# A hybrid decoder layer on eight cores: one activation table set and halved sums at the end, sample transposes one slot later, one weight low part per turn of the mix

## The chip, the cores and the metric

The kernel runs on all 8 cores of one Trainium2 chip. Each core works on its own 128 prompt rows and its own sample sequence of 4 rows, and no core sends anything to another. A core has five engines with instruction streams of their own: PE (TensorE, matrix products; its weight loads appear as PEld), DVE (VectorE), ACT (ScalarE), POOL (GpSimd) and SP (SyncE, which here issues the weight transfers). They meet at semaphores that the program sets and waits for by hand.

The metric is the time of the slowest core in microseconds. The kernel before took 1426.26 us as the median of 3 runs (1357.58 to 1486.35); the profiled execution took 1356.06 us.

## The reference

One layer of a decoder, in float32, for a prompt of 1024 rows and for 8 sample sequences of 4 rows with 1024 cached positions each; the model width D is 1024 and the feed-forward width 2816.

```python
x = layer_norm(ALPHA * x + 0.5 * swiglu_half(x, w_ff1_up, w_ff1_down), ln1_g, ln1_b)
q, k, v, conv_in, gates = split(x @ w_in)
# A: z = q.k/sqrt(d) + b_sb ; a = exp(log_sigmoid(z) + reverse_cumsum(log_sigmoid(-z))) ; o_a = a @ v
y_a = stick_breaking(q, [k_past, k], [v_past, v]) @ w_proj_a
y_b = conv_module(conv_in) @ w_proj_b          # GLU, causal depthwise conv of 31, layer norm, silu
mix = (sigmoid(g_a) * y_a + sigmoid(g_b) * y_b) @ w_out
x = layer_norm(ALPHA * x + mix, ln2_g, ln2_b)
x = layer_norm(ALPHA * x + 0.5 * swiglu_half(x, w_ff2_up, w_ff2_down), ln3_g, ln3_b)
```

Keys and values of the past come from pages of 128 positions, found through a page table; the past keys and values of the prompt are computed by every core for all the rows it can see.

## The kernel before, in words

**Layout.** Features lie on the 128 partitions and rows along the free axis. A core's own columns are 132 (128 prompt rows, 4 sample rows); "half" below is 4 of the 8 blocks of 128 features, so 4 x 132 = 528 columns. A product in float32 accuracy is made of three in a rounded form: weights and activations are split into a high part (a CAST by ACT) and a low part (raw minus high, by POOL or DVE), and PE adds high x high, high x low and low x high.

**Weight tiles.** All weights are cut into tiles of 128 x 1024 (512 KB), numbered in the order of use in the list `STREAM`. Tile n is loaded by SP into a raw buffer (`load_tile`), ACT makes its high part (`high_act`, L411), POOL or DVE its low part (`low_part`, L416), and PE counts it off (`w_used`) when its last product is done. From the keys of the far blocks on, all low parts are DVE's. There are 3 raw buffers and 4 pairs of high and low, from the tile after `W_PA` on 5 and 8. So the load of tile n waits for the low part of tile n-5 there, and the high part of tile n for PE's use of tile n-8. How far ACT and DVE have come is written out by hand: `highs_to(act, end)` and `lows_dve(dve, end)` make every part up to `end` that isn't made yet, at that place in the engine's stream.

**Stages in time.** Feed-forward 1 for the own and near blocks; feed-forward 1 for the five far blocks, in 44 "slots" (`SLOTS`), each a half product of PE (`upb_pe`, L460, 48 matmuls) with a piece of other work behind it (projections, conv, sample attention, near attention), and after each group of 4 slots the down product (L777); far keys, values and attention; the mix; feed-forward 2; the last layer norm.

**The sample attention** has its own slots. At `CHAIN_SLOT` (24) scores of 64 rows x 1028 keys go through POOL and ACT, at slot 25 through DVE (max, L1241; scan, L1243; subtraction, L1246) and ACT's last Exp (L1216). At slot 26 PE turns the result with 9 transposes (L1168, L1170), and ACT copies it to `sat`. From `VALUE_SLOT` (27) on, PE multiplies new values (L1187) and two pages a slot (L1199); pages come in three buffers by GpSimd's indirect transfers (L1262), each waiting until the page before it in its buffer is used. At slot 31 ACT waits for the last page's product.

**The mix** (`mix_pe`, `mix_act`, `mix_dve`). PE multiplies the 8 tiles of `w_proj_a`, numbers `W_PA`+0 to +7 (tiles 0 to 7 below), then the 8 tiles of `w_out`, tiles 8 to 15; feed-forward 2 begins with tile 16. For each m of the first 8, DVE makes a *turn*: it adds the two halves of PE's sum (L481), gates it (L1922), adds the other branch (L1924), ACT rounds it (L1894 in the kernel before), and DVE makes the low part `mx` of block m-1 (L1914). Among these stand the weights' low parts: three in the first turn, two in the next two, then one. PE's first two products with `w_out` take blocks 0 to 6 of both tiles before block 7 (L1875, L1877), and each block waits for its `mx` low part. For each of the 8 products with `w_out` DVE adds the halves, then `x1o` (L1934), and from m = 1 on makes one weight low part behind it; one more follows the loop, so that two stand between the last `x1o` and the centring (L508). The second layer norm follows: mean on PE (L494), centring, squares on ACT (L521), variance on PE (L501), Ln and Exp (L525, L527), scaling (L515) and shifting (L532).

**Feed-forward 2** (`ff2_pe`, `ff2_act`, `ff2_dve`). For each of 22 blocks j: two up products into the banks 0 and 1 (L473, L475), which DVE must have emptied for j-1 (`g_sum`, `u_sum`), and one down product for 8 output blocks, of which 0 to 5 lie in banks of their own as two halves (L1972, L1974) and 6 and 7 as one sum (L1978). DVE's stream for a j is: reduce, low part, reduce, low part, product (L2032), low part, `hx` low (L2036); ACT's is Silu (L1998), high parts, `hx` high (L2003), high part(s).

**The end.** After the last down product DVE adds `acc2` and the blocks 6 and 7 (L2040), reduces the halves of the blocks 0 to 5 in one instruction (L2042) and adds them (L2045); then the third layer norm as above, with eight scalings on DVE (L515), eight shifts on ACT (L532) and an output transfer after each four (L2013). ACT's functions lie in table sets; a function of another set than the loaded one has an ACT_TABLE_LOAD ahead of it.

## Time and profile before

| what | us |
|---|---|
| median of 3 runs (lowest, highest) | 1426.26 (1357.58, 1486.35) |
| profiled execution | 1356.06 |
| its span, first to last instruction, slowest core (core 2) | 1354.2 |
| spans of the 8 cores | 1349.5 to 1354.2 |
| PE busy | 1312.1 (97%) |
| PE's share of the chain that ended last | 88% |
| DVE busy, ACT busy, POOL busy | 755.2, 588.0, 345.3 |
| bytes moved | 171.80 MB, mean 127 GB/s |

The page gives each engine's busy time and, in slices of 33.9 us, how busy it was; the chain that ended last goes back from the last instruction to whatever released it. PE's slices are at 9 tenths almost throughout. The exceptions are the first one (waiting for the first tiles) and those from 1150 us on and at the end, where the granted clock of PE (PEclk) has its only 7s too. DMA is at 7 to 8 tenths in the mix and in feed-forward 2. All times in the text are microseconds from the start of the span unless a stretch is named.

### The profile page before, as it was taken

Reading aid. Unit: us, or ns where it says so; the run is one execution under the profiler, and the core shown is the slowest. Engines: PE = TensorE matmul, PEld = TensorE weight load, DVE = VectorE, ACT = ScalarE, POOL = GpSimd, SP = SyncE. Lnnn points to the kernel's source line nnn. Section 1 sums busy time; section 2 is a strip of 40 time slices with the busy share of each in tenths; the row PEclk is TensorE's granted clock in tenths of the full one; section 3 lists DMA queues with packets and bytes.
Section 4 is the critical chain, followed back from the end, with each engine's and each line's share of the span. In section 5 each row is a group of like instructions: output and inputs, shape, how many; then the busy total and the mean of one; then the engine's idle time right before and its main releaser. Section 6 shows DMA issues by size and latency. Waiting matters only on the chain.

```text
span 1354.2 us, 22415 instructions; the slowest of 8 cores (1349.5 to 1354.2 us)
## 1 busy us (share of the span) xinstructions
PE 1312.1 (97%) x9157; PEld 1273.6 (94%) x9157; DVE 755.2 (56%) x1261; ACT 588.0 (43%) x843; POOL 345.3 (26%) x174
## 2 busy tenths in 40 slices
PE   6999999999999999999999999999989999899996
PEld 6999999999999999999999889898979999789996
DVE  3223222224685767858532313687687774877773
ACT  5333432324452534425233223654465555455563
POOL 3555555656002020100335342332600000000000
PEclk9999999999999999999999999999999999799998
DMA  7543443432442543525644232221213022748880
GB/s 214 172 157 109 137 128 110 132 103 78 132 139 91 165 133 113 161 87 164 145 163 136 88 125 63 78 66 44 79 54 103 32 63 96 246 144 276 267 264 18
DMA packets 52062, 171.80 MB, mean 127 GB/s; under 512 B 7924, under 2 KB 10612, under 8 KB 51960
## 3 DMA queue, kind: packets, MB, share of 16 engines
q1 hardware_dynamic: 46592, 158.82, 37.7%
q0 software_dynamic: 2304, 8.39, 1.9%
q10 hardware_dynamic: 3064, 3.16, 1.2%
...
q14 instruction: 29, 0.24, 0.1%
...
## 4 chain that ended last, share of the span: by engine, by line
PE 88%; DVE 6%; issue 2%; ACT 2%; DMA 1%; SPq 0%; DVEq 0%; ACTq 0%
PE ps L460 37%; PE ps L777 10%; PE ps L473 9%; PE ps L583 7%; PE ps L1646 3%; PE ps L475 3%; PE ps L923 3%; PE ps L1637 3%; PE ps L1972 2%; PE ps L1978 1%; DMA raw<-in_w_tiles 1%; PE ps L1441 1%; DVE wl L416 1%; PE ps L562 1%; PE ps L1708 1%
## 5 line engine op out<-in xcount | busy, mean ns | idle before, releaser
L416 POOL TENSOR_TENSOR wl<-raw,wh 128x1024 fp32r<-128x1024 f32 x123 | 298.8, 2444 | 575.8 <-ACT wh L411 575.5
L411 ACT CAST wh<-raw 128x1024 fp32r<-128x1024 f32 x236 | 244.0, 1046 | 374.8 <-PE ps L460 130.8
L460 PE MATMUL ps<-xb,wh 128*128 128x320 f32 x1408 | 267.3, 311 | 0.0
L460 PEld LDWEIGHTS ps<-xb,wh 128*128 128x128 f32 x1408 | 221.5, 189 | 4.7 <-issue 4.0
L460 PE MATMUL ps<-xa,wh 128*128 128x388 f32 x800 | 206.8, 340 | 0.0
L416 DVE TENSOR_TENSOR wl<-raw,wh 128x1024 fp32r<-128x1024 f32 x113 | 137.1, 1221 | 54.1 <-ACT wh L411 53.8
L460 PE MATMUL ps<-xb,wl 128*128 128x320 f32 x704 | 161.0, 310 | 0.0
L460 PEld LDWEIGHTS ps<-xa,wh 128*128 128x128 f32 x800 | 146.0, 188 | 0.0
L460 PE MATMUL ps<-xa,wl 128*128 128x388 f32 x400 | 135.9, 340 | 0.0
L854 DVE TENSOR_TENSOR acc_b<-acc_b,ps 128x640 f32<-128x640 f32 x80 | 65.6, 821 | 99.3 <-PE ps L777 99.3
L460 PEld LDWEIGHTS ps<-xb,wl 128*128 128x128 f32 x704 | 118.4, 189 | 0.0
L777 PE MATMUL ps<-ghb,wh 128*128 128x320 f32 x320 | 99.3, 310 | 0.5 <-DVE acc_b L854 0.5
L777 PE MATMUL ps<-ghb,wl 128*128 128x320 f32 x320 | 98.8, 309 | 0.0
L777 PE MATMUL ps<-glb,wh 128*128 128x320 f32 x320 | 98.8, 309 | 0.0
L649 DVE SCALAR_TENSOR_TENSOR tma<-tma,ps 128x388 f32<-128x388 f32 x22 | 12.3, 558 | 151.8 <-PE ps L460 146.8
L1008 DVE SCALAR_TENSOR_TENSOR taps<-glu,wdw,taps 128x162 f32<-128x162 f32 x224 | 83.5, 447 | 0.0
L473 PE MATMUL ps<-xa,wh 128*128 128x264 f32 (+1 forms) x320 | 79.2, 338 | 0.0
L460 PEld LDWEIGHTS ps<-xa,wl 128*128 128x128 f32 x400 | 75.1, 188 | 0.0
L475 PE MATMUL ps<-xa,wl 128*128 128x132 f32 (+1 forms) x320 | 73.7, 230 | 0.0
L835 DVE SCALAR_TENSOR_TENSOR tmb<-tmb,ps 128x640 f32<-128x640 f32 x22 | 18.1, 821 | 94.8 <-PE ps L460 94.7
L629 DVE TENSOR_TENSOR acc_a<-acc_a,ps 128x388 f32<-128x388 f32 x88 | 48.0, 557 | 30.9 <-PE ps L583 30.9
L777 PEld LDWEIGHTS ps<-ghb,wh 128*128 128x128 f32 x320 | 60.2, 188 | 1.8 <-issue 1.0
...
## 6 DMA issues: line engine op xcount, KB each, us to landing
raw<-in_w_tiles SPq DMA_DIRECT2D x262, 512.0 KB, 4.2
raw_more<-in_w_tiles SPq DMA_DIRECT2D x32, 512.0 KB, 5.3
...
```

What stands on the lines that cost most here:

```text
L411: act.copy(high(n), raw_tile(n)).then_inc(S["w_high"], 1)
L416: eng.tensor_tensor(low(n), raw_tile(n), high(n).bitcast(F32), ALU.subtract) \
L460: mm = pe.matmul(out, w(n, kb * P, (kb + 1) * P), x[:, part, kb, cols], start=(kb == 0 and k == 0), stop=(kb == KB - 1 and k == 2))
L473: pe.matmul(out.rearrange("p (h n) -> p h n", h=2), high(n, kb * P, (kb + 1) * P), both, start=(kb == 0), stop=False, skip_group_check=True)
L475: mm = pe.matmul(out[:, 0:width], low(n, kb * P, (kb + 1) * P), both[:, 0, :], start=False, stop=(kb == KB - 1), skip_group_check=True)
L583: mm = pe.matmul(ps[:, 4 + d % 4, 0:TA], w(n + k, d * P, (d + 1) * P), x[:, 2 * (g % 2) + k, :], start=(k == 0 and i == 0), stop=(k == 1 a ...
L629: dve.tensor_tensor(acc_a[:, d, :], acc_a[:, d, :], ps[:, 4 + d % 4, 0:TA], ALU.add) \
L777: mm = pe.matmul(ps[:, 2 * (d % 2) + c, 0:CH], w(n + k, d * P, (d + 1) * P), x[:, (2 * g + k) % 3, BOTH[c]], start=(k == 0 and i == 0), st ...
L854: dve.tensor_tensor(duo(acc_b[:, d, :]), duo(acc_b[:, d, :]), pset(d % 2), ALU.add) \
L923: mm = pe.matmul(ps[0:n, bank, 0:2 * P], xa[:, x, kb, cols], w(tile, off, off + 2 * P), start=(kb == 0 and k == 0), stop=(kb == KB - 1 and ...
L1008: dve.scalar_tensor_tensor(out=dst, in0=src, scalar=wdw[:, i, j:j + 1], in1=dst, op0=ALU.mult, op1=ALU.add).then_inc(S["tap_done"], 1)
L1637: mm = pe.matmul(ps[:, bank, 0:CH], w(tile, kb * P, (kb + 1) * P), xb[:, x, kb, BOTH[part]], start=(kb == 0 and k == 0), stop=(kb == KB - ...
```

## The change

It does four things, without changing what is computed.

1. `VALUE_SLOT` is 28 instead of 27, and the transposes of the sample attention with ACT's two copies stand in slot 27 instead of 26. The page loads that go with `VALUE_SLOT` move along.
2. In the mix each of DVE's eight turns makes one weight low part, ahead of `mx` low, where there were three, two, two and then one. Behind each product with `w_out` one more is made from the first on (two there), none behind the eighth, and two after the centring; so at the start of feed-forward 2 DVE has made tiles up to 20 instead of 23, and ACT's high parts up to 21 instead of 23. The rest falls into j = 0 of feed-forward 2.
3. The last down product takes the output blocks in the order 6, 7, 0 to 5 and signals after block 2; DVE reduces and adds the blocks 0 to 2, then 3 to 5, and PE's sum for the mean waits for them in three groups.
4. At the end the table set that holds Ln and Exp is loaded ahead of the squares; the scaling by the inverse deviation is two instructions over four blocks each, and the weight of the layer norm goes into ACT's instruction as its scale, beside the bias.

```diff
--- before.py
+++ after.py
@@ -52,7 +52,7 @@
 NORM_SLOT = 20
 PAGE_SLOT = 20
 CHAIN_SLOT = 24
-VALUE_SLOT = 27
+VALUE_SLOT = 28
 PAIR_SLOT = 32
 PB_SLOTS, PB_LATE = (35, 36, 43), 6
 PB_EARLY = len(PB_SLOTS)
@@ -1160,7 +1160,7 @@
                                        pg[:, page_slot(page), e * P:(e + 1) * P], start=(e == 0), stop=(e == KB - 1))
                         if e == KB - 1:
                             mm.then_inc(S["s_scores"], 1)
-            if s == CHAIN_SLOT + 2:
+            if s == CHAIN_SLOT + 3:
                 pe.wait_ge(S["s_a"], 1)
                 pe.wait_ge(S["s_z"], 3)
                 pe.wait_ge(S["ln_log"], 1)
@@ -1214,7 +1214,7 @@
             elif s == CHAIN_SLOT + 1:
                 act.wait_ge(S["s_log"], 1)
                 act.activation(es[:, :], es[:, :], ACT.Exp).then_inc(S["s_a"], 1)
-            elif s == CHAIN_SLOT + 2:
+            elif s == CHAIN_SLOT + 3:
                 act.wait_ge(S["s_turned"], 1)
                 act.copy(sat[:, 0:PAGES, :], ps[:, 6, :].rearrange("p (k r) -> p k r", k=PAGES)).then_inc(S["s_at"], 1)
                 act.copy(sat[0:DQ, PAGES, :], ps[0:DQ, 7, 0:SROWS]).then_inc(S["s_at"], 1)
@@ -1888,12 +1888,12 @@
         def mix_act(act):
             highs_to(act, W_PA + 1)
             hi_part(act, ax, cy, "b_o", KB, slice(KB - 2, KB))
-            highs_to(act, W_OUT)
+            highs_to(act, W_PA + 4)
             for m in range(KB):
+                highs_to(act, W_PA + m + 5)
                 act.wait_ge(S["mix_done"], m + 1)
                 act.copy(mx[:, m, 0, :], mixr[:, m, :]).then_inc(S["mix_hi"], 1)
-                highs_to(act, W_OUT + m + 1)
-            highs_to(act, W_FF2 + KB)
+            highs_to(act, W_FF2 + 6)
             ln_act_square(act, 1, x1o, lsq)
             ln_act_rstd(act, 1, 7, tlog[:, 0, :], tlog[:, 1, :])
             for kb in range(KB):
@@ -1922,11 +1922,10 @@
                 dve.tensor_tensor(mixr[:, m, :], sig_a[:, m, :], tsum[:, t % 2, :], ALU.mult).then_inc(S["mix_a"], 1)
                 dve.wait_ge(S["mix_a"], t + 1)
                 dve.tensor_tensor(mixr[:, m, :], mixr[:, m, :], sig_b[:, m, :], ALU.add).then_inc(S["mix_done"], 1)
+                lows_dve(dve, W_PA + m + 4)
                 if m:
                     mix_low(m - 1)
-                lows_dve(dve, W_PA + RING + min(2 * m + 2, m + 4))
             mix_low(KB - 1)
-            lows_dve(dve, W_OUT + KB)
             dve.wait_ge(S["x1_back"], 16)
             for m in range(KB):
                 t = KB + m
@@ -1934,10 +1933,10 @@
                 dve.scalar_tensor_tensor(out=x1o[:, m, :], in0=x1o[:, m, :], scalar=ALPHA, in1=tsum[:, t % 2, :],
                                          op0=ALU.mult, op1=ALU.add).then_inc(S["res_done"], 1)
                 dve.sem_inc(S["mix_a"], 1)
-                if m:
-                    lows_dve(dve, W_FF2 + m)
-            lows_dve(dve, W_FF2 + KB)
+                if m < KB - 1:
+                    lows_dve(dve, W_OUT + m + 5)
             ln_dve_centre(dve, 1, x1o, 6)
+            lows_dve(dve, W_FF2 + 5)
             for kb in range(KB + 1):
                 if kb < KB:
                     ln_dve_scale(dve, 1, x1o, tlog[:, 1, :], kb)
@@ -1964,7 +1963,8 @@
                 tile_ready(pe, n)
                 pe.wait_ge(S["h_lo"], j + 1)
 
-                for d in range(KB):
+                last = j == FT - 1
+                for d in (6, 7, 0, 1, 2, 3, 4, 5) if last else range(KB):
                     bank = 2 + d % 6
                     if d < 6:
                         out = ps[:, bank, 0:2 * NQ]
@@ -1977,6 +1977,8 @@
                         for k, (w, x) in enumerate(((high, 0), (high, 1), (low, 0))):
                             mm = pe.matmul(ps[:, bank, 2 * NQ:3 * NQ], w(n, d * P, (d + 1) * P), hx[:, j % 3, x, :],
                                            start=False, stop=(j == FT - 1 and k == 2), skip_group_check=True)
+                    if last and d == 2:
+                        mm.then_inc(S["down_out"], 1)
                 mm.then_inc(S["w_used"], 1)
 
             up(0)
@@ -1986,7 +1988,7 @@
                     up(j + 2)
                 down(j)
             keep_warm(pe, 2, 0)
-            ln_pe(pe, 2, acc2, 0, "y_sum", [3] * 6 + [1] * 2)
+            ln_pe(pe, 2, acc2, 0, "y_sum", [3] * 3 + [5] * 3 + [1] * 2)
             keep_warm(pe, 1, 1)
             ln_pe_var(pe, 2, 1, lsq)
 
@@ -2004,11 +2006,14 @@
                 highs_to(act, PLACE["f2", j, 1] + KB + 1)
                 if j >= 2:
                     highs_to(act, PLACE["d2", j - 2] + KB + 1)
+            nc.scalar.preload_act_table_set("natural_log_exp_and_others")
             ln_act_square(act, 2, acc2, lsq)
             ln_act_rstd(act, 2, 1, tlog[:, 0, :], tlog[:, 1, :])
             for h, half in enumerate(HALVES):
+                act.wait_ge(S["ln_scaled"], KB + 2 + h)
                 for kb in range(half.start, half.stop):
-                    ln_act_shift(act, 2, acc2, x1o[:, kb, :], kb, "ln_aff")
+                    act.activation(x1o[:, kb, :], acc2[:, kb, :], ACT.Identity, bias=lnp[:, 7, kb:kb + 1],
+                                   scale=lnp[:, 6, kb:kb + 1]).then_inc(S["ln_aff"], 1)
                 act.wait_ge(S["ln_aff"], KB + half.stop)
                 act.dma_start(O["y_t"][:, half, :], x1o[:, half, :]).then_inc(S["y_saved"], 16)
 
@@ -2035,19 +2040,26 @@
                 dve.wait_ge(S["h_hi"], j + 1)
                 dve.tensor_tensor(hx[:, j % 3, 1, :], h, hx[:, j % 3, 0, :].bitcast(F32), ALU.subtract) \
                     .then_inc(S["h_lo"], 1)
-            dve.wait_ge(S["w_used"], W_END)
+            dve.wait_ge(S["down_out"], (KB - 1) * (2 * FG - 1) + 2 * KB)
             dve.wait_ge(S["acc2_done"], KB)
             dve.scalar_tensor_tensor(out=acc2[:, 6:8, :], in0=acc2[:, 6:8, :], scalar=ALPHA, in1=ps[:, 2:4, 2 * NQ:3 * NQ],
                                      op0=ALU.mult, op1=ALU.add).then_inc(S["y_sum"], 1)
-            dve.tensor_reduce(hbuf[:, 0:6, :], ps[:, 2:8, 0:2 * NQ].rearrange("p d (h n) -> p d n h", h=2),
-                              mybir.AxisListType.X, ALU.add).then_inc(S["y_sum"], 1)
-            dve.wait_ge(S["y_sum"], 2)
-            dve.scalar_tensor_tensor(out=acc2[:, 0:6, :], in0=acc2[:, 0:6, :], scalar=ALPHA, in1=hbuf[:, 0:6, :],
-                                     op0=ALU.mult, op1=ALU.add).then_inc(S["y_sum"], 1)
-            dve.wait_ge(S["y_sum"], 3)
+            for n, d in enumerate((0, 3)):
+                if d:
+                    dve.wait_ge(S["w_used"], W_END)
+                dve.tensor_reduce(hbuf[:, d:d + 3, :],
+                                  ps[:, 2 + d:5 + d, 0:2 * NQ].rearrange("p d (h n) -> p d n h", h=2),
+                                  mybir.AxisListType.X, ALU.add).then_inc(S["y_sum"], 1)
+                dve.wait_ge(S["y_sum"], 2 * n + 2)
+                dve.scalar_tensor_tensor(out=acc2[:, d:d + 3, :], in0=acc2[:, d:d + 3, :], scalar=ALPHA,
+                                         in1=hbuf[:, d:d + 3, :], op0=ALU.mult, op1=ALU.add).then_inc(S["y_sum"], 1)
+            dve.wait_ge(S["y_sum"], 5)
             ln_dve_centre(dve, 2, acc2, 0)
-            for kb in range(KB):
-                ln_dve_scale(dve, 2, acc2, tlog[:, 1, :], kb)
+            dve.wait_ge(S["ln_rstd"], 3)
+            dve.wait_ge(S["ln_sq"], 5)
+            for h, half in enumerate(HALVES):
+                dve.tensor_tensor(acc2[:, half, :], acc2[:, half, :],
+                                  tlog[:, 1, :].unsqueeze(1).broadcast_to([P, KB // 2, NQ]), ALU.mult).then_inc(S["ln_scaled"], 1)
 
 
 
```

How this moves the instructions is shown at three places. The first is DVE in the mix, its first three turns; `wl` is a weight's low part, `tsum` the sum of the halves, `mx` the low part that PE waits for. Before:

```order
L481 TENSOR_REDUCE tsum<-ps 128x132
L1922 TENSOR_TENSOR mixr<-sig_a,tsum 128x132
L1924 TENSOR_TENSOR mixr<-mixr,sig_b 128x132
L416 TENSOR_TENSOR wl_more<-raw_more,wh_more 128x1024
L416 TENSOR_TENSOR wl<-raw_more,wh 128x1024
L416 TENSOR_TENSOR wl<-raw,wh 128x1024
L481 TENSOR_REDUCE tsum<-ps 128x132
L1922 TENSOR_TENSOR mixr<-sig_a,tsum 128x132
L1924 TENSOR_TENSOR mixr<-mixr,sig_b 128x132
L1914 TENSOR_TENSOR mx<-mixr,mx 128x132
L416 TENSOR_TENSOR wl<-raw,wh 128x1024 x2
L481 TENSOR_REDUCE tsum<-ps 128x132
```

and with the change:

```order
L481 TENSOR_REDUCE tsum<-ps 128x132
L1922 TENSOR_TENSOR mixr<-sig_a,tsum 128x132
L1924 TENSOR_TENSOR mixr<-mixr,sig_b 128x132
L416 TENSOR_TENSOR wl_more<-raw_more,wh_more 128x1024
L481 TENSOR_REDUCE tsum<-ps 128x132
L1922 TENSOR_TENSOR mixr<-sig_a,tsum 128x132
L1924 TENSOR_TENSOR mixr<-mixr,sig_b 128x132
L416 TENSOR_TENSOR wl<-raw_more,wh 128x1024
L1914 TENSOR_TENSOR mx<-mixr,mx 128x132
L481 TENSOR_REDUCE tsum<-ps 128x132
L1922 TENSOR_TENSOR mixr<-sig_a,tsum 128x132
L1924 TENSOR_TENSOR mixr<-mixr,sig_b 128x132
```

The three low parts of the first turn and the two of each of the next two have become one a turn, ahead of `mx`; the first turn has no `mx`.

The second place is ACT at the start of feed-forward 2, from the Silu of j = 0 on; `wh` is a weight's high part. Before:

```order
L1998 ACT_TABLE_LOAD
L1998 ACTIVATE hbuf<-hbuf 128x132
L411 CAST wh_more<-raw_more 128x1024
L2003 CAST hx<-hbuf 128x132
L411 CAST wh_more<-raw 128x1024
L1998 ACTIVATE hbuf<-hbuf 128x132
L411 CAST wh_more<-raw 128x1024
```

and with the change:

```order
L2000 ACT_TABLE_LOAD
L2000 ACTIVATE hbuf<-hbuf 128x132
L411 CAST wh<-raw 128x1024
L411 CAST wh<-raw_more 128x1024
L411 CAST wh_more<-raw_more 128x1024
L2005 CAST hx<-hbuf 128x132
L411 CAST wh_more<-raw 128x1024
L2000 ACTIVATE hbuf<-hbuf 128x132
L411 CAST wh_more<-raw 128x1024
```

Three high parts now stand between the first Silu and the first `hx`, where there was one; from the next Silu on the two are the same.

The third is the end of DVE's stream, as a piece of the difference:

```order
-L2040 SCALAR_TENSOR_TENSOR acc<-acc,ps 128x264
-L2042 TENSOR_REDUCE hbuf<-ps 128x792
-L2045 SCALAR_TENSOR_TENSOR acc<-acc,hbuf 128x792
...
+L2045 SCALAR_TENSOR_TENSOR acc<-acc,ps 128x264
+L2050 TENSOR_REDUCE hbuf<-ps 128x396
+L2054 SCALAR_TENSOR_TENSOR acc<-acc,hbuf 128x396
+L2050 TENSOR_REDUCE hbuf<-ps 128x396
+L2054 SCALAR_TENSOR_TENSOR acc<-acc,hbuf 128x396
 L508 TENSOR_TENSOR acc<-acc,ps 128x528 x2
-L515 SCALAR_TENSOR_TENSOR acc<-acc,lnp,tlog 128x132 x8
+L2061 TENSOR_TENSOR acc<-acc,tlog 128x528 x2
```

The reduce over six blocks and its addition are two pairs over three blocks, and eight scalings are two.

## Rows read from the trace of the kernel before

**Rows 1.** Spans and mean granted clock of the cores.

```profile
core 0: 1350.3 us, clock 0.990
...
core 2: 1354.2 us, clock 0.987
```

**Rows 2.** Windows, core 2: length, busy and count of PE, PEld, DVE, ACT, POOL; clock; DMA.

```profile
1170.00:1180.00 10.00, 6.62 (x29) 6.03 (x28) 9.73 (x21) 5.00 (x8) 0.00 (x0) 0.50 0.78 260
...
1225.00:1325.00 100.00, 100.00 (x862) 100.00 (x861) 77.60 (x120) 58.39 (x85) 0.00 (x0) 1.00 0.82 256
```

**Rows 3.** Waits of PE: who for whom, total us, times, longest.

```profile
PE ps L1168 <- ACT es L1216: 1.8, 1, 1.8
```

**Rows 4.** Chain, 745 to 770 us, then DMA issues (KB each where fixed, us to landing).

```profile
757.17 7.24 PE ps L460 x48
...
pg<-in_cache_v,rows_i POOLq DMA_INDIRECT x8, 5.3
```

**Rows 5.** Timeline of DVE in the turns of the mix: start, us, instruction.

```profile
1156.02 1.22 DVE L416 TENSOR_TENSOR wl<-raw_more,wh 128x1024 fp32r<-128x1024 f32 x1
...
1169.57 0.42 DVE L481 TENSOR_REDUCE tsum<-ps 128x132 f32<-128x264 f32 x1
...
1171.91 0.42 DVE L481 TENSOR_REDUCE tsum<-ps 128x132 f32<-128x264 f32 x1
...
1177.60 0.29 DVE L1914 TENSOR_TENSOR mx<-mixr,mx 128x132 fp32r<-128x132 f32 x1
```

**Rows 6.** Timeline of PE in the mix, idle time before an instruction in brackets.

```profile
1164.22 0.39 PE L473 MATMUL ps<-x,wh 128*128 128x264 f32 x1 [2.21 <-DVE tsum L481]
...
1177.95 0.59 PE L1875 MATMUL ps<-mx,wh_more 128*128 128x264 f32 x1 [1.65 <-DVE mx L1914]
...
1182.25 0.33 PE L473 MATMUL ps<-mx,wh_more 128*128 128x264 f32 x1
```

**Rows 7.** Timeline of DVE at the products with `w_out` and the centring.

```profile
1188.44 0.42 DVE L481 TENSOR_REDUCE tsum<-ps 128x132 f32<-128x264 f32 x1
...
1190.25 0.42 DVE L481 TENSOR_REDUCE tsum<-ps 128x132 f32<-128x264 f32 x1
...
1194.32 0.30 DVE L1934 SCALAR_TENSOR_TENSOR x1o<-x1o,tsum 128x132 f32<-128x132 f32 x1
...
1197.56 1.31 DVE L508 TENSOR_TENSOR x1o<-x1o,ps 128x528 f32<-128x528 f32 x2
```

**Rows 8.** The chain at the load of tile 23; then DMA issues of weights.

```profile
1188.55 6.77 DMA raw_more<-in_w_tiles
...
raw_more<-in_w_tiles SPq DMA_DIRECT2D x32, 512.0 KB, 5.3
```

**Rows 9.** Timeline of ACT, DVE and PE at the start of feed-forward 2.

```profile
1212.02 1.04 ACT L411 CAST wh_more<-raw_more 128x1024 fp32r<-128x1024 f32 x1
...
1213.49 0.42 DVE L481 TENSOR_REDUCE hbuf<-ps 128x132 f32<-128x264 f32 x1
...
1214.49 0.34 PE L473 MATMUL ps<-x,wh 128*128 128x264 f32 x1
```

**Rows 10.** The chain after the last products of feed-forward 2.

```profile
1334.33 0.17 PE ps L1972
...
1334.57 0.69 PE ps L1978 x6
...
1335.70 1.73 DVE hbuf L2042
...
1338.50 2.44 PE ps L494 x12
...
1346.65 1.28 ACT L527
...
1348.29 0.37 DVE acc L515
...
1348.68 1.30 ACT x1o L532 x4
```

## The prediction

> **What bounds the kernel now.** I read the spans of the cores first. Core 2 is the slowest at 1354.2 us, core 0 ends at 1350.3 [rows 1]; the difference goes with a lower mean clock, so I take all terms from core 2 and keep the 3.9 us between them in mind for the range. The profiled execution took 1356.06, 1.9 more than its span. The sum is made against it; it is 4.9% below the median of the runs shown (1426.26) and just below the lowest of them (1357.58), and my number is for an execution like it.
>
> The windows come next. In feed-forward 2 PE is busy for 100 of 100 us at the full 2.4 GHz [rows 2]: whatever is gained or lost ahead of it arrives undiminished at the end, and no engine beside PE can shorten it. In the mix, from 1170 to 1180, PE is busy 6.62 of 10 us at a granted clock of 0.50, the lower level of 1.2 GHz, while DVE is busy 9.73 [rows 2]. There DVE is the bound. Then the waits of PE: one of them, 1.8 us, is for the last Exp of the sample attention [rows 3]. Last the chain at the end: behind PE's last product it goes through DVE, PE, ACT's table load and ACT's shifts with no cover at all [rows 10]. So the four edits lie on four exposed places, and each gets its own sum.
>
> **1. Sample transposes a slot later.** PE stands 1.8 us in front of them [rows 3]. With the change it does a half product of 7.24 us [rows 4] first, and the operand is ready long before: **gain 1.8**. No work is added. What could be late next is a page. Its load starts when the page before it in the buffer has been used, and now page 11 too has only one half product between its start and its use, where the 14 us of a down product lay before. The load takes 5.3 us to land and 7.24 us cover it [rows 4]; the later pages had this cover already. On POOL the low parts queued behind the wait are for slots further on. I cost it at nothing; without cover it would be at most the 1.8 again. ACT's wait at slot 31 for the last page now comes right after PE's product, with a down product to hide it.
>
> **2. The mix.** Three and two weight low parts per turn go out of the way of `mx`.
>
> - A turn with one low part takes 1171.91 - 1169.57 = 2.34 us [rows 5]. With the change the second turn can start where the second low part starts now, at 1156.02 [rows 5], and seven turns on, at 1156.02 + 7 x 2.34 = 1172.4, the `mx` of block 6 is there. Today it ends at 1177.60 + 0.29 = 1177.9 [rows 5]: 5.5 earlier. PE keeps up: at the full clock it has a tile every 1.93 us (862 matmuls in 100 us, 50 to three tiles [rows 2]).
> - PE then does block 6 and the rest of both tiles. Today that runs from 1177.95 to 1182.25, 4.3 us, at the lower clock that came after the gap of 2.21 us ahead of 1164.22 and those behind it [rows 6]. PE will still stand before block 6, so I keep 4.3 and get 1176.7. At the full clock it would be about half; I keep that for the range.
> - Now the low parts that were skipped come due. A turn behind a product with `w_out` takes 1190.25 - 1188.44 = 1.81 us with one low part of 1.2, so 0.6 without [rows 5, 7]. There will be one turn with two (3.0), six with one (10.9) and one with none (0.6): 14.5 in all, 1176.7 + 14.5 = 1191.2. PE's own six tiles would need 11.3, so DVE becomes the bound here and gives part of the lead back: the last `x1o` ends at 1194.62 today [rows 7], 3.4 later.
> - The centring starts at 1197.56 today, 2.9 us behind the last `x1o` [rows 7], because two low parts stand between. With these behind it, only PE's last block of the mean is left, some 0.4 (2.44 for twelve passes of six blocks [rows 10]): centring at 1191.7, a lead of 5.9.
> - ACT must first make the high part of tile 21. Its load waits for the low part of tile 16, made at about 1176.7 + 3.0 + 4 x 1.81 = 1186.9. It lands 5.3 us later at the median, 6.77 as the load of tile 23 did [rows 8]; with the cast's 1.04 [rows 9] the squares start at 1193.2 (to 1194.7), against 1197.56 + 0.7 today. The lead is **5.1** (3.6 to 5.9), and the second layer norm keeps it.
>
> At feed-forward 2 the other debts fall due. I write this in today's times. ACT's first cast behind the first Silu starts at 1212.02 [rows 9]. Now it is tile 22's, and DVE's second low part of j = 0 waits for it: 1213.1, low part to 1214.2, product to 1214.5, low part 23 to 1215.7, `hx` low to 1216.0, and only then the reduce of 0.42 [rows 9] that empties bank 0 for j = 2: 1216.4. PE wants that bank at 1214.49 [rows 9]; today it has been free since 1213.91. That is a new **stall of 1.9** (0 to 2.5: a core whose clock is low there arrives later and stands less). After it DVE, busy 77.6% [rows 2], catches up within a few blocks. Net of part 2: 5.1 - 1.9 = **3.2**.
>
> **3. The sums at the end.** T = 1334.57 + 0.69 = 1335.26 is PE's last product. A block of 0 to 5 takes 0.24, so blocks 6, 7, 0, 1, 2 are done at T - 0.7. DVE needs 0.4 for 6 and 7, 0.9 for half of the reduce (1.73 for all), 0.5 for half of the addition (1338.50 - 1337.43 = 1.07 for all), then 0.9 and 0.5 again [rows 10]: T + 2.5 against T + 3.24. PE then has three blocks to sum instead of six, 1.2 instead of 2.44 [rows 10]. **Gain 0.7 + 1.2 = 1.9.**
>
> **4. One table set.** The load ahead of Exp stands in the chain with 1.28 us [rows 10] and goes: **gain 1.28**. The one ahead of Ln is hidden today and will be, as ACT idles before the squares. The Trainium skill, "ScalarE: Activation LUTs", section "What ACT_TABLE_LOAD costs", gives a drain of about 1.38 us on top of the load; by that the gain would be 2.7 and the forecast 1.4 lower. In the chain 0.36 us lie between the load's end at 1347.93 and DVE's start at 1348.29 [rows 10], which the Exp itself fills; I go by 1.28. The scaling in two gives some back: ACT starts 0.39 behind DVE's first block today [rows 10], and with the change behind four blocks, some 0.7 (1.31 for two instructions of that size [rows 7]). **Loss 0.3.** ACT's shifts, 1.30 for four, stay the bound behind that.
>
> **Sum:** 1.8 + 3.2 + 1.9 + 1.3 - 0.3 = 7.9 us, 1356.06 - 7.9 = **1348**. A measurement of this kernel tells about 2%, 27 us, from no change; this is 0.6%.
>
> **The rivals.**
>
> - *The clock is kept (chance 0.14).* If PE's gaps in the mix are short enough to stay at 2.4 GHz, the 4.3 us become about 2.1; at the end the 1.2 become 0.8 and the variance behind it is faster too; and the stall of 1.9 can be near nothing. Core 0's earlier end speaks for such luck. It gives 1341 to 1345.
> - *Regular gaps pull the clock down (0.08).* With the change PE works 1.9 of each 2.34 us in the mix and stands the rest, turn after turn. If it is granted 1.2 GHz there, a tile takes 3.5 or more, five tiles of the mix lose 1.2 each against the turn, and 5.8 of the 7.9 are gone: 1354. The Trainium skill, "TensorE: Matmul & The Clock Gate", section "A second HAM failure mode: psum-queue depth-cycling", says that frequent small idles between groups of matmuls make the clock swing. Against it: a stand of 1.8 us ahead of the transposes [rows 3] is followed by 7.24 us for 48 matmuls [rows 4], the full rate.
> - *A page comes late, or the sample stall moves (0.07).* Then part 1 gives nothing: 1350.
> - *The raw buffers run dry (0.06): slower than before.* In feed-forward 2, at 1.93 us a tile, five raw buffers must turn over once in 9.7. Today it starts with loads up to tile 28 under way; with the change loads stop at tile 25 for some 10 us, until j = 0, and the lead is gone. A turnover is landing + cast + low part, 5.3 + 1.04 + 1.22 = 7.6, or 9.0 with 6.77 [rows 5, 8, 9]. It decides above a landing of 7.4 us: at 8.2 each of 13 turnovers costs 0.8, 10 us in all, and with the 7.9 gained the time is 1358. For it speaks that all cores then load close together at 256 GB/s [rows 2]; against it that the median is 2 us below the point.
>
> My forecast's own chance is 0.65, from 1345 to 1351. The range of 8 in 10 reaches into the first rival and over the second: 1341 to 1355. Faster by over 2% needs three times the gain of all edits, 0.02; slower by over 2% needs twice the last rival, 0.03; within 2%, 0.95.
>
> **What the changed profile would show.** Right: no wait of PE for the sample Exp, and no wait on a page's product; turns of 2.34 from 1156 on and `mx` of block 6 near 1172.4 less 1.8; DVE without idle time behind the products with `w_out`; squares some 5 us earlier (7 with part 1); one wait of PE for `hbuf`'s reduce at j = 2, near 2 us; one table load at the end, and Ln and Exp side by side. Wrong: PE's pieces in the mix at the lower clock before 1170; ACT waiting for `raw` before the squares longer than 2 us; any wait of PE for a weight's low part in feed-forward 2; PE idle in slots 28 to 31.

## The result and the profile after

The changed kernel takes **1348.31 us**, the median of five runs (1347.41 to 1502.42), against 1358.15 for five runs of the kernel before taken with them. The ratio is 0.9933, 95% interval 0.9921 to 0.9945: 9 us faster, and within the 2% below which a change was called none. The comparisons leave out executions in which one die ran at a lower clock throughout (1502.42, and 1426.26 and 1486.35 before). The forecast was 1348.0, from 1341 to 1355. The profiled execution of the changed kernel took 1348.31, with core 7 the slowest. Below, an engine *stands* where it waits, and a core *has the stretch* near some time where PE is granted 1.2 GHz there instead of 2.4.

The spans of the cores, after; against [rows 1], all eight are lower, seven at a slightly higher mean clock and core 6 at the same:

```profile
core 0: 1343.0 us, clock 0.995
...
core 7: 1346.5 us, clock 0.992
```

The windows of core 7 after: length, busy time and count of PE, PEld, DVE, ACT, POOL, then granted clock, DMA share, GB/s. Against [rows 2] PE is still all of feed-forward 2, but in the mix the clock is 0.66 over the ten microseconds where it was 0.50:

```profile
1160.00:1170.00 10.00, 7.88 (x60) 7.32 (x60) 9.69 (x24) 5.23 (x9) 0.00 (x0) 1.00 0.76 233
1170.00:1180.00 10.00, 8.10 (x49) 8.01 (x47) 5.74 (x12) 4.39 (x5) 0.00 (x0) 0.66 0.43 125
1225.00:1325.00 100.00, 100.00 (x861) 100.00 (x860) 76.93 (x120) 56.36 (x84) 0.00 (x0) 1.00 0.74 245
```

**Where the time went.** Each core starts its first projection at a slightly different time, and cores differ in when their clock is low. So I cut every core's time at the start of the same instructions and took the median of the eight differences. These are worked out from the traces' timelines, in us:

```
stretch                                         before after  slot  mix   sums  table
first PE product of L777 to the mix's first     812.8  809.5  809.7 813.5 813.7 812.8
to the first square of layer norm 2              47.0   43.2   47.2  43.5  47.1  47.3
to its first scaling                              3.6    3.5    3.6   3.5   3.6   3.6
to the last low part of hx                      128.3  129.6  128.4 130.0 129.1 128.4
to the first sum of the end                       5.0    4.3    5.0   5.0   4.3   5.0
to the centring                                   4.9    4.5    4.9   5.1   4.5   4.9
centring to Ln                                    3.5    3.5    3.5   5.4   3.5   3.5
Ln to Exp                                         1.7    0.4    1.7   1.7   1.7   0.4
Exp to the last store's issue                     3.8    4.9    3.8   3.8   3.8   3.8
```

(The last four columns are the experiments with one edit each, below.) The whole change gains 3.3 + 3.8 + 0.7 + 0.4 + 1.3 and gives back 1.3 at feed-forward 2 and 1.1 in the last stretch; medians of parts don't add exactly, and from end to end the median core gains 6.8 (1010.7 to 1003.9). The slowest cores of the two profiles differ by 7.7 us, the runs by 9: the profiled execution of before, 1356.06, is a quick one, as 35 later runs of that kernel have a median of 1357.53.

**The turns of the mix** take what was forecast. Timelines of DVE and PE, core 7 after, with the idle time before an instruction in brackets:

```profile
1167.16 0.43 DVE L481 TENSOR_REDUCE tsum<-ps 128x132 f32<-128x264 f32 x1
...
1169.51 0.43 DVE L481 TENSOR_REDUCE tsum<-ps 128x132 f32<-128x264 f32 x1
...
1171.65 0.50 DVE L1914 TENSOR_TENSOR mx<-mixr,mx 128x132 fp32r<-128x132 f32 x2
1176.30 0.43 DVE L481 TENSOR_REDUCE tsum<-ps 128x132 f32<-128x264 f32 x1 [4.15 <-PE ps L1877]
...
1191.72 1.32 DVE L508 TENSOR_TENSOR x1o<-x1o,ps 128x528 f32<-128x528 f32 x2 [0.58 <-PE ps L494]
```

```profile
1160.15 0.36 PE L473 MATMUL ps<-x,wh 128*128 128x264 f32 x1 [0.28 <-DVE wl L416]
...
1169.64 0.39 PE L1875 MATMUL ps<-mx,wh_more 128*128 128x264 f32 x1 [1.15 <-DVE mx L1914]
...
1171.99 0.59 PE L1875 MATMUL ps<-mx,wh_more 128*128 128x264 f32 x1 [1.90 <-DVE mx L1914]
...
1176.28 0.31 PE L1877 MATMUL ps<-mx,wl_more 128*128 128x132 f32 x1
```

A turn is 1169.51 - 1167.16 = 2.35, and the one low part in it keeps DVE busy to the end. PE stands 0.28 a turn for that low part. At the end it stands 1.15 and 1.90, and behind the second its product takes 0.59 instead of 0.39, at 1.2 GHz. From 1171.99 it needs 4.3 for block 6 and the rest, as before. DVE stands those 4.15.

**The gate of tile 21**, timeline of ACT, core 7 after:

```profile
1189.43 1.04 ACT L411 CAST wh_more<-raw_more 128x1024 fp32r<-128x1024 f32 x1 [2.63 <-DMA raw_more<-in_w_tiles]
...
1191.94 1.04 ACT L411 CAST wh<-raw 128x1024 fp32r<-128x1024 f32 x1 [0.21 <-DMA raw<-in_w_tiles]
1192.89 1.17 ACT L521 ACTIVATE lsq<-x1o 128x528 f32<-128x528 f32 x2
```

ACT stands for loads, makes tile 21's high part at 1191.94 and only then the squares, 1.17 behind the centring's start (0.7 to 2.0 on the eight cores); in the kernel before it was 0.7 on every core.

**The start of feed-forward 2**, core 0 after, from the timelines of ACT, DVE and PE:

```profile
1201.02 0.32 ACT L2000 ACTIVATE hbuf<-hbuf 128x132 f32<-128x132 f32 x1
1201.24 1.03 ACT L411 CAST wh<-raw 128x1024 fp32r<-128x1024 f32 x1
1202.18 1.04 ACT L411 CAST wh<-raw_more 128x1024 fp32r<-128x1024 f32 x1
1203.13 1.04 ACT L411 CAST wh_more<-raw_more 128x1024 fp32r<-128x1024 f32 x1
1204.08 0.30 ACT L2005 CAST hx<-hbuf 128x132 fp32r<-128x132 f32 x1
...
1204.79 0.29 DVE L2041 TENSOR_TENSOR hx<-hbuf,hx 128x132 fp32r<-128x132 f32 x1
1204.99 0.43 DVE L481 TENSOR_REDUCE hbuf<-ps 128x132 f32<-128x264 f32 x1
...
1205.48 0.50 PE L473 MATMUL ps<-x,wh 128*128 128x264 f32 x1 [1.61 <-DVE hbuf L481]
```

This is the forecast's chain, link by link: Silu, three casts, the cast of `hx`, its low part, the reduce that empties bank 0, and PE 1.61 late. Only core 0 shows it; the seven others have no such wait of PE but the clock at 0.66 to 0.9 between 1200 and 1210.

**The pace of feed-forward 2.** The delay of the first `hx` has a second price, which no wait of PE shows. From the third block on DVE and ACT finish an `hx` every 5.91 us, before and after. Core 3 after, timelines of DVE and ACT:

```profile
1280.92 0.29 DVE L2041 TENSOR_TENSOR hx<-hbuf,hx 128x132 fp32r<-128x132 f32 x1
...
1284.07 0.29 DVE L2037 SCALAR_TENSOR_TENSOR hbuf<-hbuf 128x132 f32<-128x132 f32 x1
1285.69 1.23 DVE L416 TENSOR_TENSOR wl_more<-raw,wh_more 128x1024 fp32r<-128x1024 f32 x1 [1.32 <-ACT wh_more L411]
1286.83 0.29 DVE L2041 TENSOR_TENSOR hx<-hbuf,hx 128x132 fp32r<-128x132 f32 x1
```

```profile
1284.40 0.30 ACT L2005 CAST hx<-hbuf 128x132 fp32r<-128x132 f32 x1 [1.56 <-DVE hbuf L2037]
1284.61 1.99 ACT L411 CAST wh_more<-raw 128x1024 fp32r<-128x1024 f32 x2
```

From one `hx` to the next it is 1286.83 - 1280.92 = 5.91. DVE's product releases ACT's cast of `hx`, the weight cast behind that releases DVE's next low part, and so on: each waits for the other, DVE 1.32 and ACT 1.56 a block, and neither for PE. PE alone needs 5.82 for a block, as in all blocks of the kernel before from the third on. It starts behind DVE and catches up 0.09 with each block. Before, the first `hx` was there 9.8 to 10.4 us behind the scaling and PE never caught up; after, it comes at 12.1 on every core. On the four cores where PE keeps the better clock (1, 3, 4 and 5) it does catch up, and its last 3 to 10 blocks go at 5.91. In the window from 1225 to 1325 core 3 does 854 products where core 7, above, does 861, both at clock 1.00:

```profile
1225.00:1325.00 100.00, 100.00 (x854) 99.86 (x853) 74.32 (x118) 56.65 (x83) 0.00 (x0) 1.00 0.71 234
```

So the loss at feed-forward 2 has three forms. Core 0 stands 1.61 (130.2 us from the scaling to the last `hx`). Cores 2, 6 and 7 have twice the stretch that five cores of before have (clock 0.66 to 0.67 in those ten microseconds): 129.8 to 129.9. The other four have the same clock as those five, and take 128.9 to 129.5 where those took 128.3. This is read from the traces; no experiment changes the loop of DVE and ACT by itself.

**The end**, the chain of core 7 after, against [rows 10]:

```profile
1330.63 0.43 DVE acc L2045
1331.07 0.90 DVE hbuf L2050
...
1334.12 0.96 PE ps L494 x6
...
1338.70 0.38 ACT tlog L525
...
1339.11 0.32 ACT tlog L527
...
1339.45 0.72 DVE acc L2061
...
1340.20 1.67 ACT x1o L2015 x4
...
1342.28 1.66 ACT x1o L2015 x4
```

No table load stands between Ln and Exp. But DVE's scaling is 0.72 where the first block was 0.37, and four shifts take 1.67 where they took 1.30.

### The profile page after: what moved, and what is told of

The parts are those of the page before. It is cut to its first block, busy times and chain, and to the rows that moved or that the text cites. A ratio compares the mean times of both kernels' runs of the same rounds, so it can differ in the third digit from the quotient of the medians.

```text
span 1346.5 us, 22403 instructions; the slowest of 8 cores (1342.5 to 1346.5 us)
## 1 busy us (share of the span) xinstructions
PE 1308.7 (97%) x9157; PEld 1270.1 (94%) x9157; DVE 754.6 (56%) x1257; ACT 587.1 (44%) x842; POOL 345.1 (26%) x174
## 4 chain that ended last, share of the span: by engine, by line
PE 89%; DVE 6%; issue 2%; ACT 2%; DMA 1%; DVEq 0%; SPq 0%; ACTq 0%
PE ps L460 37%; PE ps L777 10%; PE ps L473 9%; PE ps L583 7%; PE ps L1646 4%; PE ps L475 3%; PE ps L923 3%; PE ps L1637 3%; PE ps L1972 2%; PE ps L1978 1%; DVE wl L416 1%; DMA raw<-in_w_tiles 1%; PE ps L1441 1%; PE ps L562 1%; PE ps L1708 1%
```

## Experiments: one edit at a time

The four edits, each put alone into the kernel before, on one chip:

```
            median   ratio to before, 95% interval
slot        1354.22  0.9976  0.9950 to 1.0002
mix         1354.03  0.9969  0.9949 to 0.9989
sums        1354.93  0.9971  0.9945 to 0.9996
table       1355.98  0.9992  0.9966 to 1.0018
```

(before: 1357.53.) The gains are 3.3, 3.5, 2.6 and 1.6, 11.0 in all; less the 1.1 that the scaling costs (below) 9.9, against 9.2 from 1357.53 to 1348.31. The ratios alone give 12.5 in all. Within the intervals of some 3 us each they add up. Slot and table alone are not clear of no change by their times; what they do is shown by the stretches in the table above.

**The slot alone.**

```diff
-VALUE_SLOT = 27
+VALUE_SLOT = 28
-            if s == CHAIN_SLOT + 2:
+            if s == CHAIN_SLOT + 3:
...
```

> The kernel before with the first edit alone: sample transposes, their copies and the sample values one slot later. Theory A, the forecast's step 1: PE's wait of 1.8 us for the last Exp goes and nothing else changes, 1.8 us less on every core. Theory B, from the two traces: before, five of eight cores spend the 10 us from 840 to 850 at a mean granted clock of 0.83 and three cores those from 990 to 1000, which costs each of them about 1.6 us; with the whole change five cores have no such stretch ahead of the mix. If the removed wait and the moved sample products are what spares them that, this kernel reaches the first product of the mix 3.4 us earlier on most cores (1.8 on those that pay in the far attention), and the kernel gains 1.8 to 3.4. Rival C: that stretch has nothing to do with the edit and comes and goes by chance; then the kernel before, profiled again, shows it missing too, and this one shows it on about as many cores as before.

Theory B holds in size. Up to the mix's first product four of the eight cores gain 3.4 (812.8 to 809.4) and the median core 3.1, of which 1.8 is the wait. The rest is a stretch at a lower clock that five cores don't have any more. Windows of core 0, before:

```profile
840.00:850.00 10.00, 10.00 (x55) 9.06 (x54) 2.58 (x6) 3.97 (x6) 2.41 (x1) 0.83 0.20 68
```

and of core 0 with the slot alone:

```profile
840.00:850.00 10.00, 10.00 (x67) 9.26 (x67) 4.97 (x7) 6.53 (x10) 4.79 (x2) 1.00 0.21 59
```

PE is busy all the time in both, at a mean clock of 0.83 and of 1.00. In the four kernels without the edit (before, mix, sums, table) every core has one such stretch, near 840 or near 990: 32 of 32. In the ten profiles with it 33 of 80 have one. And 9 of those 32 have another near 757, right behind the stand of 1.8 us, and none of the 80. With the edit, most cores without any are at 809.4 and most with one at 810.7 to 811.0. That the edit spares them is shown by the counts; whether by the stand that is gone or by the products that moved is not, nor why PE's clock falls near 840 at all, some 85 us after the stand and with PE busy from 820 to 850.

**The mix alone.**

```diff
-            highs_to(act, W_OUT)
+            highs_to(act, W_PA + 4)
...
+                lows_dve(dve, W_PA + m + 4)
                 if m:
                     mix_low(m - 1)
-                lows_dve(dve, W_PA + RING + min(2 * m + 2, m + 4))
...
```

> The kernel before with the second edit alone: one weight low part per turn in the mix, the high parts likewise. Theory A, the forecast: squares 5.1 us earlier than before, then a stall of 1.9 of PE at the third block of feed-forward 2, 3.2 us less in all. Theory B, from the two traces' medians over the cores: the squares come only 3.1 earlier, counted from the mix's first product, and feed-forward 2 gives back 0.8, so 2.3 us less. Rival C: part of that came from the first edit (a core that keeps its clock ahead of the mix also keeps it in the mix); then this kernel gains under 1.5.

To the squares 3.6 is gained, and 1.7 lost in feed-forward 2, 1.9 net. That is nearest to theory B (3.1, 0.8, 2.3); theory A's 5.1 is not there. By the times alone the three theories can't be told apart (3.5, give or take 2.7). The centring-to-Ln stretch of 5.4 is the clock, low on five of eight cores there in this profile and on one in that of before.

**The sums alone.**

```diff
-                for d in range(KB):
+                last = j == FT - 1
+                for d in (6, 7, 0, 1, 2, 3, 4, 5) if last else range(KB):
...
-            ln_pe(pe, 2, acc2, 0, "y_sum", [3] * 6 + [1] * 2)
+            ln_pe(pe, 2, acc2, 0, "y_sum", [3] * 3 + [5] * 3 + [1] * 2)
...
```

> The kernel before with the third edit alone: the last product ends with blocks 3 to 5, the sums are made in two halves and the mean takes blocks 0 to 2 while the second half is summed. Theory A, the forecast: 0.7 by DVE's earlier start and 1.2 by three passes less behind the last addition, 1.9 us. Theory B, from the medians over the cores: the first sum starts 0.7 earlier against the last product, but the centring only 0.4 more, 1.1 us in all. Rival C: the wait for the mean grows, as PE stands in two pieces and is granted 1.2 GHz for both; then 0.5 or less.

0.7 and 0.4 in the median: theory B. The forecast took its 2.44 for the mean from core 2, which ran at 1.2 GHz for most of it.

**The table alone.**

```diff
+            nc.scalar.preload_act_table_set("natural_log_exp_and_others")
             ln_act_square(act, 2, acc2, lsq)
```

> The kernel before with the table set of Ln and Exp loaded once ahead of the last squares, and nothing else; the shifts stay as they were. Theory A, the forecast: the load of 1.28 us between Ln and Exp goes from the chain, 1.3 us less. Theory B, by the Trainium skill's page ScalarE: Activation LUTs (a drain of about 1.38 on top of a load): 2.7 us less. Rival C: another load takes its place, ahead of the shifts or ahead of the squares (the new one is not hidden when ACT comes late from its last high part), and the time stays. The rows that decide: how many table loads stand behind PE's last product, and the time from Ln's start to Exp's end.

The timeline of ACT, core 3 of this kernel:

```profile
1333.10 1.28 ACT L2007 ACT_TABLE_LOAD   x1
1345.17 1.26 ACT L521 ACTIVATE lsq<-acc 128x528 f32<-128x528 f32 x2 [10.78 <-DVE acc L508]
1347.97 0.37 ACT L525 ACTIVATE tlog<-ps,eps 128x132 f32<-128x132 f32 x1 [1.54 <-PE ps L501]
1348.37 0.31 ACT L527 ACTIVATE tlog<-tlog 128x132 f32<-128x132 f32 x1
```

The one load lies in ACT's idle time, and Exp follows Ln by 0.4 instead of 1.7: 1.3 us, theory A. The drain that the Trainium skill, "ScalarE: Activation LUTs", section "What ACT_TABLE_LOAD costs", puts on top is not in this chain: a gain of 2.7 is refuted.

## Experiments: what the parts cost

These start from the changed kernel. It was run once more among them:

> The changed kernel again, beside the two others of this set, to compare them with it on one chip; and to count once more on how many cores the clock is low for ten microseconds between 840 and 850 or 990 and 1000. Theory A: the moved transposes spare about half of the cores that stretch (22 of 48 had it in the six kernels with the edit, 32 of 32 in the four without it), so some 3 to 5 cores show it, and the time is 1348.3 again. Rival B: the count was chance of one run; then 8 cores show it or none.

1348.02, ratio 0.9932; two cores (2 and 4) have the stretch near 990, fewer than the three to five of theory A and far from eight.

**Without the new scaling**: VectorE scales with gamma block by block, ScalarE's shifts have only a bias.

```diff
-                act.wait_ge(S["ln_scaled"], KB + 2 + h)
                 for kb in range(half.start, half.stop):
-                    act.activation(x1o[:, kb, :], acc2[:, kb, :], ACT.Identity, bias=lnp[:, 7, kb:kb + 1],
-                                   scale=lnp[:, 6, kb:kb + 1]).then_inc(S["ln_aff"], 1)
+                    ln_act_shift(act, 2, acc2, x1o[:, kb, :], kb, "ln_aff")
...
```

> The changed kernel without its new scaling: gamma is again applied by VectorE block by block, ScalarE's shifts have a bias alone; the one table set, the sums in halves and everything else stay. Theory A, from the medians of the changed kernel: from Exp's start to the last store's issue it took 4.9 us against 3.8 before, so the scaling in two with gamma in the shift costs 1.1 and not the 0.3 of the forecast; this kernel ends 1.1 us earlier than the changed one, near 1347.2. Within it, the later start of the shifts is the smaller part, and four shifts with a scale pointer at 1.67 against 1.30 are 0.74 of it. Rival B, the forecast: 0.3 us earlier, nothing that can be seen.

Chain of its core 1:

```profile
1340.28 0.37 DVE acc L515
...
1340.67 1.30 ACT x1o L532 x4
...
1342.38 1.29 ACT x1o L532 x4
```

From Exp to the last store it is 3.8 on all cores, 4.9 with the scaling: 0.35 for the start (0.72 against 0.37) and 0.37 for each four shifts, 1.1 in all. Theory A by the trace. The time, 1348.16 (ratio 0.9938, 0.9925 to 0.9951), doesn't show it, and by the time alone rival B stands. In this profile the median core loses 0.7 up to the mix against the changed kernel (four of eight cores have the stretch near 990, against three and two) and 0.2 to 0.4 ahead of the squares. Neither place was edited, and together they hide the 1.1. A shift with a second pointer operand costs 0.09 us more; the Trainium skill's page "ScalarE: Activation LUTs", section "What ACT_TABLE_LOAD costs", says about 93 ns for each such operand, and the trace agrees with (1.67 - 1.30) / 4 = 0.093.

**`hx` ahead of the casts.** At j = 0 the three casts go behind the cast of `hx`, and DVE puts off two low parts.

```diff
-                highs_to(act, PLACE["f2", j, 0] + KB + 1)
+                if j:
+                    highs_to(act, PLACE["f2", j, 0] + KB + 1)
...
+                late = {0: (0, 1, 2), 1: (2, 2, 1)}.get(j, (0, 0, 0))
+                lows_dve(dve, n + 1 - late[0])
...
```

> The changed kernel with the debts at feed-forward 2's start in another order: at j = 0 ScalarE makes the high part of hx right behind Silu and the three weight casts after it, VectorE puts off the low parts of tiles 22 and 23 until the reduce of j = 1 is done. Theory A, the forecast's stall: what PE loses there is the chain Silu, three casts, hx, reduce; now the reduce of j = 1 comes some 2.5 us earlier, PE's wait of 1.6 (seen on core 0) goes, and where the clock is low there the kernel gains what PE arrives late with, 0.8 us in the median of the cores and up to 1.9 on the fastest. Rival B: the stall and the stretch at the lower clock are one budget: whatever PE doesn't wait it loses at 1.2 GHz, and the time from the scaling of the second layer norm to the last hx stays at 129.1 us. Rival C: the low parts put off come too late for PE; then PE waits for the low part of tile 22 or 23.

Slower than the changed kernel: 1351.45, ratio 0.9965 (0.9953 to 0.9977). PE's wait at j = 2 is gone, but another comes some 13 us later, by a way that none of the three theories had. Windows and the timeline of ACT, core 5:

```profile
1200.00:1205.00 5.00, 4.82 (x21) 4.63 (x22) 2.51 (x6) 4.55 (x12) 0.00 (x0) 0.56 0.05 9
1205.00:1210.00 5.00, 5.00 (x35) 5.00 (x35) 2.59 (x5) 3.83 (x5) 0.00 (x0) 0.76 0.28 98
```

```profile
1214.11 1.05 ACT L411 CAST wh_more<-raw 128x1024 fp32r<-128x1024 f32 x1 [1.86 <-DMA raw<-in_w_tiles]
...
1217.04 1.05 ACT L411 CAST wh<-raw_more 128x1024 fp32r<-128x1024 f32 x1 [1.67 <-DMA raw_more<-in_w_tiles]
```

A low part frees its raw buffer. Put off, it leaves the DMA nearly idle (share 0.05 and 9 GB/s over five microseconds; 0.19 and 58 on core 5 of the changed kernel, as far behind its scaling). The loads land late, ACT waits for them, and PE waits for a reduce at 1222.70 (0.96; 1.97 on core 2). From there on PE goes at the 5.91 of DVE and ACT on most cores, so the delay isn't made up. That is the forecast's fourth rival in kind, the raw buffers run dry, for two loads and not at each turnover. In the changed kernel ACT waits for no load from 1203 to 1250 on cores 0 and 7, and on three of the others for under 1 us in all.

**Squares not gated**: tile 21's high part is left to feed-forward 2.

```diff
-            highs_to(act, W_FF2 + 6)
+            highs_to(act, W_FF2 + 5)
```

> The changed kernel with ScalarE's high parts ahead of the second layer norm's squares ending one tile earlier (tile 20 instead of 21). Theory A, the forecast's gate: the squares wait for the load and cast of tile 21; from the first centring to the first square it is 0.7 us where ScalarE is free and 0.8 to 1.9 in the changed kernel, so the squares come 0 to 1.2 earlier, 0.7 in the median; but tile 21's cast then stands ahead of Silu at feed-forward 2 or behind it, and the stall there grows by about 1.0: no gain or a loss of 0.3. Rival B: the debt at feed-forward 2 is hidden by the lower clock there, and 0.7 us arrive.

The squares follow the centring by 0.7 to 0.8 on every core, 0.4 earlier against the mix's first product in the median, and the stretch behind the scaling grows from 129.6 to 132.4: 1350.67, ratio 0.9952. Theory A in kind, but the debt costs 2.7, not 1.0. Waits of PE, core 5, 1197 to 1240:

```profile
PE ps L473 <- DVE hbuf L481: 2.6, 2, 1.9
```

So a weight part put off costs more at feed-forward 2 than it saves ahead of it.

**The clock kept in the mix**: two and four products of no use in PE's waits of 1.15 and 1.90.

```diff
                     for kb in kbs:
+                        if m == 0 and kb in (KB - 3, KB - 2):
+                            keep_warm(pe, 2 if kb == KB - 3 else 4, 4)
                         pe.wait_ge(S["mix_lo"], kb + 1)
```

> The changed kernel with two and four warming products of PE (0.46 us each in the layer norm) put into its waits of 1.15 and 1.90 us for the last blocks of mx. They compute nothing that is used. Theory A, the rival of the forecast that the clock is kept: with no long stand ahead of block 6 the granted clock stays at 2.4 GHz, the 4.3 us from there to the end of the first product take 2.1, and the layer norm behind it is 2.1 earlier: near 1346. Rival B: the clock falls all the same (the small stands of 0.28 a turn have brought it down, or the products warm too little); then no change. Rival C: the 2.1 are won, but the squares wait for tile 21's load instead (its wait was 2.63 us for the tile before) and less than 1 us arrives.

PE's timeline and the window, core 7:

```profile
1166.61 1.84 PE L1841 MATMUL ps<-wdw,avg 128*128 128x240 f32 x8
1168.67 0.39 PE L1877 MATMUL ps<-mx,wh_more 128*128 128x264 f32 x1 [0.22 <-DVE mx L1916]
```

```profile
1170.00:1180.00 10.00, 9.93 (x86) 9.81 (x85) 8.56 (x14) 4.53 (x5) 0.00 (x0) 1.00 0.65 218
```

Theory A in the trace: all eight cores keep 1.00 there, and the last `x1o` starts 1.9 earlier (39.37 behind the mix's first product against 41.22), the squares 1.6. The time is 1347.51, ratio 0.9932 (0.9918 to 0.9945), the same as the changed kernel's 0.9933 and 0.9932: of the 1.6, 0.5 is lost at feed-forward 2 (130.1) and the rest is within the noise.

**Debts paid ahead.** ACT's eight shifts for the residual move into feed-forward 2, a cast takes their place, and DVE makes tile 21's low part ahead of the scaling.

```diff
-            for kb in range(KB):
-                ln_act_shift(act, 1, x1o, acc2[:, kb, :], kb, "acc2_done")
+            highs_to(act, W_FF2 + 7)
...
-            lows_dve(dve, W_FF2 + 5)
+            lows_dve(dve, W_FF2 + 6)
...
+                if 2 <= j < KB + 2:
+                    ln_act_shift(act, 1, x1o, acc2[:, j - 2, :], j - 2, "acc2_done")
```

> The changed kernel with the weight debts paid ahead of feed-forward 2 instead of in it: VectorE makes the low part of tile 21 ahead of the second layer norm's scaling, where it idles 1.13 us; ScalarE makes the high part of tile 22 behind its shifts for x2, and its eight shifts for the residual (2.46 us) move to blocks 2 to 9 of feed-forward 2. Theory A, debts: the two kernels that put off one cast, or the low parts of two tiles, lost 2.7 and 2.3 us from the second layer norm's scaling to the last hx; paid ahead, the 1.3 us that the changed kernel loses there against the kernel before come back, since Silu comes 1.2 earlier with one cast less behind it, and the loads of the raw buffers start sooner: 128.3 instead of 129.6 us, the time near 1347.0. Rival B: PE is bound there by the stretch at 1.2 GHz that both kernels have, and gains nothing. Rival C: the low part ahead of the scaling delays it by as much as it saves.

1349.03, ratio 0.9937: no gain. Silu does come 1.4 earlier and no core waits for `hbuf`, but six of eight cores run the first blocks at a clock of 0.66 to 0.83 and take 128.9 to 130.7; the two that don't take 127.0 and 127.1. That is rival B, and it names the larger term: **with the chain of casts shortened, what feed-forward 2 still loses is mostly the clock.** To it comes the pace of DVE and ACT, at which two to eleven of PE's last blocks go on five of the eight cores.

**Together**, with the old scaling and the warm mix:

> The changed kernel with three edits together: the debts paid ahead of feed-forward 2, gamma applied by VectorE block by block again, and the warming products in the mix. From the parts: 1.1 us from the tail, 1.1 to 1.5 from the mix, 1.3 from feed-forward 2, together 3.5 to 3.9: near 1344.6 if they add up (theory A). Rival B: they share one wait, the gate of tile 21's load ahead of the squares, which the warm mix only makes longer; then 2.0 to 2.5, near 1346.

1345.08, ratio 0.9910 (0.9895 to 0.9925): 2.9 less than the changed kernel's 1348.02 beside it, between the two theories. From scaling to last `hx` it is 128.6, four cores with the stretch and four without.

**And the clock kept in the layer norm too.**

```diff
+                if L == 1 and k == KB - 1:
+                    keep_warm(pe, 2, 4)
                 pe.wait_ge(S[ready], counts[kb])
...
-            keep_warm(pe, 3, 4)
+            keep_warm(pe, 4, 4)
             ln_pe_var(pe, 1, 7, lsq)
-            keep_warm(pe, 4, 4)
+            keep_warm(pe, 8, 4)
```

> The kernel with the three edits together (debts ahead, gamma on VectorE, warm mix), and more warming products in the second layer norm: two ahead of the last block of the mean (PE waits 1.32 us there), four instead of three behind it, eight instead of four ahead of feed-forward 2, so that its first product starts later and runs without the small stands between the blocks of x2. In that kernel four cores have no lower clock around 1200 and take 127.0 to 127.9 us from the scaling to the last hx, four have it and take 129.3 to 129.6; every run of the changed kernel has it on all eight cores. Theory A: the stretch at 1.2 GHz comes from PE's thin work in the layer norm and between the blocks of x2; with it filled, all cores take 127 and the slowest ends 2 us earlier, near 1343. Rival B: it comes and goes for another reason; then some cores still show it, 129.5 us, and the time stays at 1345. Rival C: the warming products end too late (eight are 3.7 us at 2.4 GHz and 7.4 at 1.2) and delay the first product; then scaling to last hx is longer by 0.5 to 3.

Windows of core 7:

```profile
1190.00:1200.00 10.00, 9.52 (x63) 8.56 (x62) 7.64 (x21) 8.05 (x15) 0.00 (x0) 1.00 0.47 157
1200.00:1210.00 10.00, 10.00 (x88) 10.00 (x87) 9.31 (x16) 5.88 (x11) 0.00 (x0) 1.00 0.82 251
```

Theory A for the clock: in windows of ten microseconds no core of eight is below 1.00 between 1160 and 1320, and from the scaling to the last `hx` the median is 127.2. But not all cores take 127: cores 0, 3 and 6 take 128.0, 128.7 and 128.9 at the full clock. On these three ACT waited 1.0 to 2.0 us for a load at the start, and PE then goes at DVE's and ACT's 5.91 for 15 to 17 of its blocks. So the pace costs up to 2 us where the clock costs nothing. The ratio is 0.9899 (0.9883 to 0.9916), from runs of 1342.09, 1343.45, 1344.22 and 1345.77. That is faster than the kernel before and than the changed one, and by the ratios 1.5 us below the kernel without these products, though the intervals of these two overlap. Three cores still have the stretch near 990 and they are the slowest ones.

## Why the prediction was right, step by step

The number was right, 1348.0 against 1348.31, and so was the way of most of the gain. That the two agree to 0.3 us is luck: misses of 1 to 2 us on both sides cancelled, as the sum below shows.

- **Step 1, transposes a slot later, 1.8.** The wait is gone on every core, and no page is late. Too small all the same: 3.3 arrive, 1.5 of them from a stretch at 1.2 GHz that the sum left out, as the windows that it goes by, [rows 2], begin at 1170. Between the slowest cores of the two profiles only 2.1 arrived, since core 7 after still has one stretch.
- **Step 2, the mix.** The turn, `mx` of block 6 (there 22.3 behind the mix's first product; forecast 22.2) and the 4.3 behind it were right, the last `x1o` 0.5 late, the centring 0.6, the squares 0.3. Against core 2 the lead is 4.8 for a forecast 5.1. Against the median core it is 3.8: core 2 was slower than the others in this very stretch, by 1.1. (PE's six tiles, put at 11.3, are 11.6 at the prediction's own 1.93; nothing rests on it.)
- **Step 2, the new stall.** Its chain was right in each link on core 0 (1.61 for 1.9), and that a core at a low clock wouldn't stand was said. What failed is the price elsewhere: "arrives later and stands less" was taken for cheaper, and the seven cores without the stand lose 0.5 to 1.6 against the median of before, three by the clock and four by the pace.
- **Step 2, "DVE, busy 77.6%, catches up within a few blocks".** This failed, and with it "no engine beside PE can shorten it". DVE's idle 1.32 a block lies in a loop with ACT that takes 5.91, against PE's 5.82. It never catches up, in any profile: a delay of the first `hx` is carried through to the last. A share of busy time does not tell whether an engine can go faster.
- **Step 3, sums and mean, 1.9.** 1.9 against core 2, 1.1 in the median: the 1.2 for three passes of the mean was a price at 1.2 GHz.
- **Step 4, the table, 1.28.** Measured 1.3. **Its loss of 0.3** was mis-sized: 1.1. The shifts were held at 1.30 for four, as [rows 10] show them, though the change gave each a second pointer operand.
- **What the sum left out:** on core 2 the squares to the scaling of layer norm 2, and the centring to Ln of layer norm 3, held a stretch at the lower clock, 1.7 us each more than on core 7 after.

Between the slowest cores it reads 2.1 to the mix, 6.5 to the scaling (4.8 and 1.7), -3.1 in feed-forward 2 (behind the scaling core 2 had no stretch before, and core 7 has a double one), 1.9, 1.7, 1.3, -1.1: 9.2, less 1.5 because core 7 began 1.5 later (338.83 against 337.36): 7.7 for a forecast 7.9.

**The rivals.** The clock was not kept in the mix, but the warmed kernel shows what it is worth: 1.9 us at the last `x1o`, for a price of some 2.2 in the forecast. The small stands of 0.28 per turn did not pull the clock down: the window from 1160 to 1170 has 1.00. So the swing of the clock that the Trainium skill, "TensorE: Matmul & The Clock Gate", section "A second HAM failure mode: psum-queue depth-cycling", tells of did not show here. No page was late. The raw buffers did not run dry in the changed kernel, and did for two loads once two low parts were put off.
